# Per-tile sublayer boundaries, four transpose banks and a reordered start-up in a two-layer encoder kernel

**Profile.** One profiled execution on the slowest core, in us unless ns is written; L12 is line 12 of the kernel. 1 busy time (PEld: TensorE's weight loads), 2 busy tenths in 40 slices (PEclk: granted clock), 3 DMA queues, 4 the chain that ended last, 5 costly groups with the idle time before them and its releaser, 6 DMA issues. The chain is left out here.

```text
span 1867.0 us, 25871 instructions
## 1 busy us (share of the span) xinstructions
PE 1716.0 (92%) x9941; PEld 1388.2 (74%) x9941; DVE 1372.9 (74%) x1236; ACT 1087.9 (58%) x1074; POOL 51.4 (3%) x100
## 2 busy tenths in 40 slices
PE   0998998899999998989898999999999999999996
PEld 0997898679999875656676776767677766788784
DVE  4557556667776668559678887987988688898885
ACT  2344443553333345457766677777767678767773
POOL 2000000001111000000000000000000000000000
PEclk9998999899999999988899999999999999999998
DMA  9866177038887622249878998988999899999992
GB/s 298 300 236 227 58 259 261 11 123 284 311 293 260 226 83 88 84 156 360 314 288 312 336 357 296 394 317 319 364 342 365 293 351 359 385 346 340 364 346 90
DMA packets 244300, 503.84 MB, mean 270 GB/s; under 512 B 10296, under 2 KB 82144, under 8 KB 244192
## 3 DMA queue, kind: packets, MB, share of 16 engines
q1 hardware_dynamic: 228688, 451.44, 67.8%
q0 software_dynamic: 13824, 50.34, 7.3%
q10 hardware_dynamic: 1680, 0.60, 0.2%
HBM read 501.29 MB, written 1.05 MB: 269 GB/s over the span
## 5 line engine op out<-in xcount | busy, mean ns | idle before, releaser
L1404 DVE TENSOR_TENSOR wlo<-raw,whi 128x2048 fp32r<-128x2048 f32 x428 | 968.2, 2286 | 319.7 <-ACT whi L546 318.6
L546 ACT ACTIVATE whi<-raw 128x2048 fp32r<-128x2048 f32 x428 | 807.3, 1909 | 221.1 <-PE ps L863 85.5
L1225 PE MATMUL ps<-whi,ahi 128*128 128x512 f32 x896 | 300.5, 412 | 14.7 <-ACT whi L546 8.5
L1229 PE MATMUL ps<-wlo,ahi 128*64 128x512 f32 (+1 forms) x896 | 262.1, 400 | 16.6 <-DVE wlo L1404 16.5
L859 PE MATMUL ps<-ahi,whi 128*128 128x256 f32 x816 | 232.8, 285 | 2.0 <-DVE alo L1459 1.8
L863 PE MATMUL ps<-alo,whi 128*128 128x256 f32 x816 | 232.0, 284 | 0.0
L866 PE MATMUL ps<-ahi,wlo 128*128 128x256 f32 x816 | 231.8, 284 | 0.0
L1225 PEld LDWEIGHTS ps<-whi,ahi 128*128 128x128 f32 x896 | 167.9, 193 | 61.1 <-issue 24.5
L1229 PEld LDWEIGHTS ps<-wlo,ahi 128*64 128x64 f32 (+1 forms) x896 | 138.3, 157 | 91.2 <-DVE wlo L1404 28.3
L859 PEld LDWEIGHTS ps<-ahi,whi 128*128 128x128 f32 x816 | 157.5, 193 | 3.2 <-issue 3.0
L863 PEld LDWEIGHTS ps<-alo,whi 128*128 128x128 f32 x816 | 157.5, 193 | 0.3
(11 more groups left out here) (241 smaller groups left out, 2066.4 us busy)
## 6 DMA issues: line engine op xcount, KB each, us to landing
raw<-l_exp_w_gate SPq DMA_DIRECT2D x112, 1024.0 KB, 7.1
raw<-l_exp_w_up SPq DMA_DIRECT2D x112, 1024.0 KB, 7.9
raw<-l_exp_w_down SPq DMA_DIRECT2D x112, 1024.0 KB, 6.9
mraw<-mod_w POOLq DMA_DIRECT2D x96, 512.0 KB, 5.6
raw<-l_w_in SPq DMA_DIRECT2D x42, 1024.0 KB, 5.2
raw<-l_ffn_w_gate SPq DMA_DIRECT2D x14, 1024.0 KB, 5.5
raw<-l_ffn_w_up SPq DMA_DIRECT2D x14, 1024.0 KB, 6.9
raw<-l_ffn_w_down SPq DMA_DIRECT2D x14, 1024.0 KB, 6.4
```

The source lines that it names most:

```text
L546: act.activation(whi[s % SPL][:, :], raw[s % RAW][:, :], ACT.Copy).then_inc(hi_done, 1)
L1225: ins = pe.matmul(dst, stat, whi[s % SPL][:, a:a + BANK], start=start, stop=False, skip_group_check=True)
L1229: ins = pe.matmul(dst, stat, wlo[s % SPL][:, a:a + BANK], start=False, stop=stop, skip_group_check=True)
L1404: dve.tensor_tensor(wlo[s % SPL][:, :], raw[s % RAW][:, :], whi[s % SPL][:, :].bitcast(F32), ALU.subtract).then_inc(lo_done, 1)
```

**Old kernel.**

| what | before |
| --- | --- |
| time, median of 3 runs | 1867.74 us (1863.61 to 1869.09) |
| profiled execution, its own time | 1868.67 us |
| its span | 1867.0 us |
| TensorE (PE) busy | 1716.0 us, 92% |
| VectorE (DVE) busy | 1372.9 us, 74% |
| ScalarE (ACT) busy | 1087.9 us, 58% |
| mean DMA rate | 270 GB/s |

**Task.**

```python
c_act = silu(c)
for i in range(DEPTH):                      # 2 layers
    mod = c_act @ mod_w[i] + mod_b[i]       # (1024) @ (1024, 6144)
    sh_a, sc_a, g_a, sh_f, sc_f, g_f = jnp.split(mod, 6, axis=-1)
    y = mixers[i % 2](modulate(x, norm_g[i, 0], sh_a, sc_a))
    x = x + g_a * rms_norm(y, norm_g[i, 1])
    y = channel_mixers[i % 2](modulate(x, norm_g[i, 2], sh_f, sc_f))
    x = x + g_f * rms_norm(y, norm_g[i, 3])
# modulate(x, g, shift, scale) = rms_norm(x, g) * (1 + scale) + shift
# layer 0: dilated attention, dense SwiGLU; layer 1: grouped-query attention, top-2-of-8 experts
```

**Change tried.** In the start-up, `c` is loaded straight into columns by a transfer of its own, ahead of the other small vectors, and `mod_tile` begins on it without waiting for the transposed vectors. The first 16 tiles of `mod_w` are fetched by SyncE through ten buffers (the halves of three raw buffers and the four modulation buffers), the first QKV tile between the two vectors and the next ones behind; the tokens are fetched by GpSimd. The transposes of the first input come ahead of the second vector's column sums. In the boundaries, square root, reciprocal, scaling, addition and transposes go token tile by token tile; ScalarE makes the root with the mean and epsilon inside. The transposes use four banks (2, 3, 4, 5 in the order 4, 5, 2, 3 in the start-up; 4 to 7 at the boundaries), the scaling of a quarter is followed at once by its high part, and the split of the weight tile that stood inside the boundary stands behind it. Idle products for TensorE are placed anew: some added in the start-up, some taken away at the boundaries. The router's logits go to banks 2 and 3.

```diff
 
+        first_slots = [raw[SPL + i // 2][:, i % 2 * D:i % 2 * D + D] for i in range(2 * SPL)] + [m[:, :] for m in mraw]
+
+        def first_at(m):
+
+            return m if m < FIRST else m - FIRST
+
+        def turned_bank(k, q):
+            return q if k == 0 and q >= 2 else 4 + q
...
+            def first_vector(V):
+
+                for kc in range(KC):
+                    m = KC * V + kc
+                    waits(sp, mod_used, m - FIRST + 1)
+                    sp.dma_start(first_slots[first_at(m)], dram["mod_w"][0, kc * P:(kc + 1) * P, V * D:(V + 1) * D])\
+                      .then_inc(first_landed[first_at(m)], 16)
+
+            first_vector(0)
+            qkv_group(0, 0, 0, range(1))
+            first_vector(1)
+            qkv_group(0, 0, 0, range(1, SPL))
+            for k in range(SPL, 6):
+                sp.wait_ge(mod_used, FIRST + 2 * (k - SPL) + 2)
+                qkv_group(0, 0, 0, range(k, k + 1))
...
-            fetch_vector(0, 0)
-            with pool.Fori(1, 6) as v:
+            tokens = dram["x"].rearrange("o (a b c) d -> c b (o a) d", b=4, c=4)
+            for c in range(4):
+                for b in range(4):
+                    at = (c % 2 * 4 + b) * 16
+                    pool.dma_start(xs[at:at + 16, c // 2, :], tokens[c, b]).then_inc(x_landed, 16)
+            with pool.Fori(2, 6) as v:
                 fetch_vector(0, v)
...
-                    act.activation(xo[:, tt, :], srcs[tt], ACT.Square,
+                    act.activation(xo[:, tt, :], srcs[tt], ACT.Square, scale=float(D) ** -0.5,
                                    accum_out=ss[:, c, tt:tt + 1]).then_inc(sq_done, 1)
-                act.wait_ge(rs_done, 2 * c + 1)
-                act.activation(rstd[:, c, :], rms[:, c, :], ACT.Sqrt).then_inc(sqrt_done, 1)
+                    act.wait_ge(sq_done, 2 * c + tt + 1)
+                    act.activation(rms[:, c, tt:tt + 1], ss[:, c, tt:tt + 1], ACT.Sqrt,
+                                   bias=eps[:, 0:1]).then_inc(sqrt_done, 1)
 
             def modulated(k, split=True):
 
                 act.wait_ge(acol_done, k + 1)
-                for q in range(2):
-                    act.wait_ge(xT_done, 4 * k + q + 1)
-                    for j in range(2):
-                        kc = 2 * q + j
-                        ins = act.activation(ht[:, kc, :], bank(4 + q % 2, j * T, j * T + T), ACT.Identity,
-                                             bias=shift_of(k)[:, kc:kc + 1], scale=acol[:, k, kc:kc + 1])
-                    ins.then_inc(ht_done, 1)
-                if split:
-                    for q in range(4):
+                for q in range(4):
+                    if q < 2:
+                        act.wait_ge(xT_done, 4 * k + q + 1)
+                        for j in range(2):
+                            kc = 2 * q + j
+                            ins = act.activation(ht[:, kc, :], bank(turned_bank(k, q), j * T, j * T + T), ACT.Identity,
+                                                 bias=shift_of(k)[:, kc:kc + 1], scale=acol[:, k, kc:kc + 1])
+                        ins.then_inc(ht_done, 1)
+                    if split:
                         if q < 2:
                             act.wait_ge(ht_done, 2 * k + q + 1)
                         else:
...
+            act.dma_start(vcol[:, 64:72], dram["c"].rearrange("b (k p) -> p (b k)", p=P),
+                          allow_slow_non_contiguous=True).then_inc(c_landed, 16)
             act.dma_start(rows[0:64, 0, :], dram["norm_g"].rearrange("l n (k p) -> (l n k) p", p=P)).then_inc(vectors, 16)
-            act.dma_start(rows[64:72, 0, :], dram["c"].rearrange("b (k p) -> (b k) p", p=P)).then_inc(vectors, 16)
...
-            act.wait_ge(cols, 1)
+            act.wait_ge(c_landed, 16)
             act.activation(ccol[:, :], vcol[:, 64:72], ACT.Silu).then_inc(c_act, 1)
+            act.wait_ge(zeroed, 1)
             act.wait_ge(setup, SETUP)
+            act.wait_ge(x_landed, TOKENS)
             squares(0, [xs[:, tt, :] for tt in range(NT)])
-            for s in range(SPL):
+            high(0)
+            modulated(0)
+            for s in range(1, SPL):
                 high(s)
-            modulated(0)
...
-                high(m + 3 + SPL)
...
             mixer_out(1, M_WO0, 0, 8)
             before_channel(0)
             modulated(1)
+            high(M_WO0 + 3 + SPL)
...
-            def transpose_stream(k, src_ready, after=None):
-
-                src_ready()
-                for q in range(4):
-                    if q >= 2:
-                        pe.wait_ge(ht_done, 2 * k + q - 1)
-                        if after:
-                            after(q - 2)
-                    for j in range(2):
-                        for tt in range(NT):
+            def transpose_stream(k, src_ready):
+
+                for tt in range(NT):
+                    src_ready(tt)
+                    for q in range(4):
+                        for j in range(2):
                             kc = 2 * q + j
-                            ins = pe.transpose(bank(4 + q % 2, (2 * j + tt) * P, (2 * j + tt + 1) * P),
+                            ins = pe.transpose(bank(turned_bank(k, q), (2 * j + tt) * P, (2 * j + tt + 1) * P),
                                                xo[:, tt, kc * P:(kc + 1) * P], ident)
-                    ins.then_inc(xT_done, 1)
+                        if tt == NT - 1:
+                            ins.then_inc(xT_done, 1)
 
             def column_sums(V, b=7):
 
@@ -939,15 +968,18 @@
                 c = 2 * sub + 1
                 idle_products(6, ((sq_done, 2 * c + 1), (sq_done, 2 * c + 2), (rs_done, 2 * c + 2),
                                   (post_t, 2 * sub + 1), (post_t, 2 * sub + 2), (x_new, 2 * sub + 1),
-                                  (x_new, 2 * sub + 2), (sq_done, 2 * c + 4), (rs_done, 2 * c + 4)))
+                                  (x_new, 2 * sub + 2), (sq_done, 2 * c + 3)))
 
             pe.wait_ge(zeroed, 1)
             pe.wait_ge(vectors, VECTORS)
-            pe.transpose(bank(4, 0, 72), rows[0:72, 0, :], ident[0:72, 0:72])
+            pe.transpose(bank(4, 0, 64), rows[0:64, 0, :], ident[0:64, 0:64])
             pe.transpose(bank(4, 128, 224), rows[0:96, 1, :], ident[0:96, 0:96]).then_inc(turned, 1)
+            idle_products(6, [(mod_used, n) for n in range(4, KC)], 3)
             column_sums(0)
+            transpose_stream(0, lambda tt: (pe.wait_ge(xn_done, tt + 1), pe.wait_ge(cols, 1)))
+            idle_products(6, [(mod_used, n) for n in range(KC + 3, 2 * KC)], 5)
             column_sums(1)
-            transpose_stream(0, lambda: (pe.wait_ge(xn_done, 2), pe.wait_ge(cols, 1)))
+            idle_products(6, ((colsum, 2), (mcol_done, 2), (acol_done, 1), (ht_done, 1)), 5)
...
-            transpose_stream(1, lambda: pe.wait_ge(xn_done, 4))
+            transpose_stream(1, lambda tt: pe.wait_ge(xn_done, 3 + tt))
...
-            idle_products(6, ((htv_done, 3),))
-            pe.wait_ge(htv_done, 4)
...
-            transpose_stream(2, lambda: pe.wait_ge(xn_done, 6))
-            idle_products(6, ((htv_done, 5), (htv_done, 6)))
+            pe.wait_ge(mcol_done, 12)
...
-                        ins = pe.matmul(bank(6 + tt, 0, NE), ht[:, kc, tt * P:tt * P + P], rw[:, kc, :],
+                        ins = pe.matmul(bank(2 + tt, 0, NE), ht[:, kc, tt * P:tt * P + P], rw[:, kc, :],
                                         start=(kc == 0), stop=(kc == KC - 1))
                 return ins
 
 
-            transpose_stream(3, lambda: pe.wait_ge(xn_done, 8), logits_part)
+            transpose_stream(3, lambda tt: pe.wait_ge(xn_done, 7 + tt))
+            pe.wait_ge(ht_done, 7)
+            logits_part(0)
             pe.wait_ge(htv_done, 7)
             logits_part(2)
+            pe.wait_ge(ht_done, 8)
+            logits_part(1)
             pe.wait_ge(htv_done, 8)
             logits_part(3).then_inc(logits, 1)
...
-                dve.wait_ge(mod_landed[kc % MRAW], 16 * (2 * V + kc // MRAW + 1))
-                src, c = mraw[kc % MRAW][:, :], ccol[:, kc:kc + 1]
+                c = ccol[:, kc:kc + 1]
+                if isinstance(V, int) and V < 2:
+                    m = KC * V + kc
+                    dve.wait_ge(first_landed[first_at(m)], 16 * (m // FIRST + 1))
+                    src = first_slots[first_at(m)]
+                else:
+                    dve.wait_ge(mod_landed[kc % MRAW], 16 * (2 * (V - 2) + kc // MRAW + 1))
+                    src = mraw[kc % MRAW][:, :]
...
-            def root(c):
-
-                dve.wait_ge(sq_done, 2 * (c + 1))
-                dve.tensor_scalar(rms[:, c, :], ss[:, c, :], 1.0 / D, EPS, ALU.mult, ALU.add).then_inc(rs_done, 1)
-                dve.wait_ge(sqrt_done, c + 1)
-                dve.reciprocal(rstd[:, c, :], rstd[:, c, :]).then_inc(rs_done, 1)
-                dve.wait_ge(rs_done, 2 * c + 2)
+            def root(c, tt):
+
+                dve.wait_ge(sqrt_done, 2 * c + tt + 1)
```

(63 more changed lines are left out.)

**Effect.** Faster: a run takes 1.3% less time than it did.

The changed kernel takes 1843.06 us (median of 4 runs, 1841.4 to 1845.04), beside 1867.15 us for the kernel before in the same comparison: ratio 0.9874, 95% interval 0.9859 to 0.9889, 24.1 us or 1.26% faster. The profiled execution took 1842.24 us with a span of 1840.5 us; its span is 26.5 us shorter than the span before. So the two traces lie 2.4 us further apart than the medians, and a stretch of some hundred us may owe a part of its difference to that.

The account below looks back on a forecast made before the run. DMA engines, busy 0.99 of the first 57 us, were taken to limit start-up, with TensorE nearly full behind each place. Gains 14 + 1 + 12 + 2 = 29 us, less 3 for contention, gave 1842 us, range 1832 to 1853.

Parts of the forecast that it names:

- Boundaries: At three sublayer boundaries: tile 0's post-norm and addition run under tile 1's last products; 4 us each, 12 in all.
- four banks and the later weight split: At the boundaries: they shorten the way behind the norm by 1 to 2 us.
- The end: At the 16 output transfers, which take 7.31 us to issue: the first eight can start 2 us earlier.
- Start-up: Before the first product: weights needed first are fetched first, so it starts at 43 us instead of 56.85, gaining 14.
- the last modulation tile: In the start-up: the new fetch order brings it to about 35 us; VectorE ends at 36 to 38 us.
- the 6 us from there to the first product: In the start-up: transposes no longer follow VectorE's work, so about 6 us remain to the first product.
- The 10.9 MB: Start-up data due before the first product: 16 weight tiles of 0.5 MB, the tokens and one QKV weight tile.
- the 27 forecast: VectorE's start-up work after c has landed: 22 us of modulation tiles and 5 us of other work.
- A TensorE kept awake: At the start-up: keeping TensorE awake gives 1 to 2 us more, entered in the sum as 1.
- 3 us taken off for contention: Behind the shortened places: TensorE is nearly full, so little should be lost again; 3 us deducted.
- The way to the other side: Start-up: c lands near 30 us, holds every modulation tile, start-up 10 us longer, time 1875 us; slower has chance 0.03.

**Why the prediction was right in its total and wrong in some of its terms.**

The measured time, 1843.06 us, is 1 us from the predicted 1842. The main cause of the 24.1 us is the work between sublayers, ordered token tile by token tile. With the boundary part of the change alone the kernel took 1851.2 us beside 1867.3, 16.0 us less. With only that order undone the changed kernel took 1855.1 us instead of 1843.1; as ratios to the kernel before, measured beside each, that is 9.3 us.

**Boundaries: 4 us at each of three, 12 in all. The size was right, the overlap only in part.** They became shorter by 3.5, 3.5 and 4.4 us, 11.4 in all. The prediction had tile 0's post-norm and addition run under tile 1's last products, about 3 us of it. In the trace the post-norm starts 0.55 us before the last product, and the addition starts when the products are over. What the addition runs beside is ScalarE's squares and root of tile 1's output (375.47 to 376.91 us), for which VectorE had waited before with the work of both tiles. So 2.5 us instead of 4.7 pass between the first post-norm that is left and the last new tokens. It was also said that four banks and the later weight split would bring 1 to 2 us of each; that was too much. With the order by tile undone and all the rest kept, the first boundary took 14.83 us against 15.58 before, so the rest is worth 0.75 us there.

**The end: 2 us. Right.** From the last scattered addition to the output transfers it is 5.95 us instead of 8.10.

**Start-up: first product at 43 us, 14 us earlier. Wrong.** It came at 50.72, 6.1 us earlier. With the start-up part of the change alone the kernel took 1862.3 us beside 1867.3, 4.9 us less. The failed step is that the last modulation tile would be there at about 35 us and that VectorE would end its work, all of it beside the transfers, at 36 to 38. That tile landed at 39.0, and VectorE ended at 44.5; the 6 us from there to the first product were right. The 10.9 MB (the transfers named come to 10.5) were priced at the mean of 313 GB/s, but that mean covers two very different stretches: while the tokens are under way the same busy DMA engines move 248 GB/s (8 to 16 us), and from 22 to 30 us 361. VectorE waited 9.9 us for the first vector's tiles (1.07 + 2.38 + 3.52 + 2.25 + 0.65). It then waited 3.4 us more. The trace puts this down to the column sums of the first vector, during which VectorE may not overwrite its accumulator: 16 small products took 3.57 us there and 1.95 us for the second vector, once TensorE had been kept at work. But the next modulation tile landed only at 30.0 us, 0.4 us before the sums were done, so faster sums would have saved at most that much. From 30.5 on VectorE had 14 us of work left and waited for nothing. So its own work was not underrated: it was busy or between instructions for about 24 us against the 27 forecast. It could not overlap the transfers that it was assumed to overlap: first the tiles came late, then the work queued up.

Holding the tokens back raised the rate between 8 and 16 us to 388 GB/s, and gave 221 GB/s from 18 to 30 us, when they came; over 8 to 30 us it was 289 against 291 GB/s, and the kernel took 1847.3 us. With the router's weights and the two head norms (96 KB, in pieces of 32 and 256 bytes) issued after the start-up instead, it was 321 GB/s, and the first product came at 48.7 us; that kernel took 1844.9 us, which these intervals do not tell from the 1843.1.

The Trainium skill (SBUF — State Buffer, "The DMA setup-cost knee") has transfers of 64 KiB at about 138 GB/s and larger ones at more, and advises coalescing. By that rule four transfers of 256 KB for the tokens should have helped. Here they raised the rate between 8 and 16 us from 248 to 285 GB/s, but lowered it over 8 to 30 us from 291 to 280, and the first product moved from 50.7 to 51.7; so in this case the rule holds for the first stretch only and decides nothing for the time.

**A TensorE kept awake: 1 to 2 us, 1 of it in the sum. Right in kind, too small.** The first mixer is 4.4 us shorter. About 2.1 of them are the first 24 products: without idle products ahead of them they start every 0.21 us instead of every 0.12. The granted-clock column reads 1.00 in both stretches, so here the pace has to be read from the products. The Trainium skill (TensorE: Matmul & The Clock Gate, Part 1) says that the default state is throttled and activity releases it. The order agrees, since the slow products follow a start-up in which TensorE was busy 11.65 of 57 us; the two paces are 1.75 apart, the levels 1.2 and 2.4 GHz are 2 apart. Of the other 2.3 us the granted clock on record can account for most: behind the first 24 products the first mixer had the lower level for 30.7 us, before the change for 34.1. By the estimate that work at the lower level takes twice as long, these 3.4 us cost 1.7. What made the clock fall less often was not traced, and no run sets the clock alone.

**3 us taken off for contention. Wrong.** Hardly anything was given back: dense channel mixer and second mixer are longer by 0.3 and 0.2 us. The experts were even 2.9 us shorter in the profiled execution. The clock fits this too: it stood at the lower level for 34.1 us of them, against 41.0 before, which by the same estimate is 3.4 us. It is not put down to the change, for most kernels with the same code there had the 41.0 again: the two with 34.1 took 1042.3 (this one) and 1043.4 us to the last addition, the six with 41.0, the kernel before among them, 1044.1 to 1045.6. From the first gather to the output transfers, the kernels with the same end took 1048.2 (this one), 1049.3, 1050.1, 1051.1 and 1051.2 us.

So the total is right because misses cancel, and that is luck: 8 us too much for the start-up and 0.6 for the boundaries, against 2.5 us of contention that did not come, about 3.4 in the first mixer and 3 among the experts. That adds up to the 26.4 us between the two traces; the medians are 24.1 apart.

**The way to the other side**, `c` in 1,024 single elements landing near 30 us and holding everything, did not happen: it was there 5.0 us after its issue, and ScalarE worked on it at 6.6 us.

**What to carry to other kernels.**

Where a chain of norm, addition and transposes stands alone between two stages, order it by the pieces in which the producer finishes. The first piece's work then fits into time in which the engine waited for the second (here 2.2 us of VectorE's at each boundary), though no engine does less work. Price a start-up by the DMA rate of the very stretch and of the transfers in it, not by the mean, and count what the engine behind has left to do when its last late tile lands; and when one transfer is moved out of the way, ask what it will then slow. Idle products that keep TensorE awake stand in its queue like any others: keep the last batch shorter than the wait that it fills.

**What the runs showed that was not expected.**

- One megabyte of tokens, in rows 64 KB apart in memory, lowers what busy DMA engines move in all: between 8 and 16 us 388 GB/s without it, 248 with 16 transfers of 16 partitions, 285 with 4 of 64; and 221 from 18 to 30 us when it came later. Whether the source addresses, the mixing of queues or the few partitions written at a time do it stays open.
- Taking 96 KB of transfers in small pieces out of the start-up raised the rate between 8 and 30 us from 291 to 321 GB/s and brought the first product 2.0 us forward. Holding back the 1 MB of tokens did neither (289 GB/s, 52.9 us).
- 20 idle products ahead of the first real one took 6.18 us in the kernel with only the start-up changed and held it by about 2.3 us (53.12 against about 50.8); the granted clock was 0.50 from 48.5 to 51.9 us. In the changed kernel the same 20 took 4.49 us and end at 51.1; the operands were there at 49.5, so they held it by about 1.3 us.
- 1,024 elements of 4 bytes landed 5.0 us after their issue even with the large transfers issued beside them.
- How long TensorE had the lower clock level differs between kernels with the same code in that stretch: among the experts 34.1 or 41.0 us, with times of 1042.3 and 1043.4 us for the one and 1044.1 to 1045.6 for the other.
